# Partner gates by GpSimd and ScalarE, a search split by halves, and owners up to tile 26

**Profile.** One profiled execution on the slowest core, in us unless ns is written; L12 is line 12 of the kernel. 1 busy time (PEld: TensorE's weight loads), 2 busy tenths in 40 slices (PEclk: granted clock), 3 DMA queues, 4 the chain that ended last, 5 costly groups with the idle time before them and its releaser, 6 DMA issues.

```text
span 420.4 us, 5808 instructions; the slowest of 8 cores (416.8 to 420.4 us)
## 1 busy us (share of the span) xinstructions
PE 326.9 (78%) x2324; PEld 155.1 (37%) x2324; DVE 224.1 (53%) x519; ACT 72.9 (17%) x188; POOL 76.6 (18%) x50
## 2 busy tenths in 40 slices
PE   3999999999878899946684744856777778778484
PEld 1344444444334564312131624833232334232132
DVE  4623000000371310130067459797999999999995
ACT  2531000000312300000030140522211102111132
POOL 1000000000000000000005120811352413334880
PEclk9999999999989856986586596978686857675878
DMA  8999999999999999999999999997999999999992
GB/s 230 326 337 337 337 345 342 338 337 345 342 334 338 342 346 337 336 341 342 335 345 327 331 341 348 346 341 270 313 318 355 339 340 344 344 343 329 341 351 94
DMA packets 16827, 137.97 MB, mean 328 GB/s; under 512 B 2573, under 2 KB 2957, under 8 KB 4763
## 3 DMA queue, kind: packets, MB, share of 16 engines
q1 hardware_dynamic: 10832, 75.78, 53.2%
q0 software_dynamic: 5632, 61.45, 42.7%
q10 hardware_dynamic: 336, 0.37, 0.4%
HBM read 145.09 MB, written 0.26 MB: 346 GB/s over the span
## 4 chain that ended last, share of the span: by engine, by line
PE 46%; DVE 19%; DMA 18%; issue 9%; SPq 4%; POOL 2%; ACT 1%; POOLq 0%; DVEq 0%; ACTq 0%
DMA big<-in_w_pq 10%; PE psum L545 7%; PE psum L553 7%; DVE big L1491 6%; SPq L416 4%; PE psum L870 4%; PE psum L512 4%; DMA big<-in_w_wo 4%; PE psum L535 3%; PE psum L711 3%; DMA big<-in_peer_uv,late_rows 3%; PE psum L867 2%; POOL big L437 2%; PE psum L570 2%; PE psum L596 2%
## 5 line engine op out<-in xcount | busy, mean ns | idle before, releaser
L437 POOL DMA_INDIRECT big<-in_peer_uv,rows x28 | 43.6, 1557 | 305.7 <-DVE rows L1439 218.2
L1472 DVE SCALAR_TENSOR_TENSOR big<-big,keep,rows_sb 128x2048 f32<-128x2048 f32 x23 | 53.7, 2348 | 0.0
L1491 DVE SCALAR_TENSOR_TENSOR big<-big,psum 128x2048 f32<-128x2048 f32 x23 | 52.5, 2283 | 1.6 <-PE psum L870 1.5
L923 PE MATMUL psum<-big,hT 128*32 128x384 f32 x248 | 37.4, 686 | 16.9 <-DVE hT L1611 13.7
L870 PE MATMUL psum<-rows_sb,big 32*128 32x512 f32 x184 | 44.8, 891 | 0.0
L777 PE MATMUL psum<-big 128*32 128x256 f32 x256 | 25.4, 542 | 19.2 <-DMA big<-in_w_pq 17.9
L1308 DVE COPY big<-psum 128x512 f32<-128x512 f32 x1 | 0.7, 690 | 71.7 <-PE psum L570 71.7
L553 PE MATMUL psum<-big,hT 128*128 128x512 f32 x64 | 34.9, 626 | 0.0
L545 PE MATMUL psum<-big,hT 128*64 128x512 f32 x128 | 31.7, 641 | 0.0
L867 PE MATMUL psum<-big 32*128 32x128 f32 x46 | 14.8, 412 | 17.9 <-DVE big L1491 16.5
L923 PEld LDWEIGHTS psum<-big,hT 128*32 128x32 f32 x248 | 6.0, 127 | 44.2 <-DVE hT L1611 38.6
(11 more groups left out here) (289 smaller groups left out, 467.7 us busy)
## 6 DMA issues: line engine op xcount, KB each, us to landing
big<-in_w_ch SPq DMA_DIRECT2D x16, 1024.0 KB, 21.8
big<-in_w_wo SPq DMA_DIRECT2D x16, 1024.0 KB, 27.5
big<-in_w_pq SPq DMA_DIRECT2D x16, 1024.0 KB, 33.3
big<-in_w_b SPq DMA_DIRECT2D x8, 1024.0 KB, 19.2
big<-in_w_kvq SPq DMA_DIRECT2D x8, 960.0 KB, 20.0
big<-in_w_uq SPq DMA_DIRECT2D x3, 768.0 KB, 15.6
big<-in_x_all SPq DMA_DIRECT2D x2, 1024.0 KB, 8.9
big<-in_w_uk SPq DMA_DIRECT2D x2, 1024.0 KB, 13.1
```

The source lines that it names most:

```text
L437: pool.indirect_dma_start(o, None, source, bass.IndirectOffsetOnAxis(ap=index, axis=0), bounds_check=pieces * N_KEYS * N_KEYS - 1, oob_is_ ...
L923: mm(out_most[rows_of(j), :], weights_of, v_part(g, j, 0, 3), start=False, stop=False)
L1472: nc.vector.scalar_tensor_tensor(out=junk if owner else slot("u", g), in0=slot("u", g), scalar=1.0 if g < KEPT else keep[:, g:g + 1], in1= ...
L1491: nc.vector.scalar_tensor_tensor(out=slot("u", g), in0=slot("u", g), scalar=1.0, in1=partner_h1, op0=ALU.mult, op1=ALU.mult, accum_out=dot ...
```

**Old kernel.**

- median of 3 runs (range): 421.54 us (421.29 to 422.82)
- profiled execution, its time: 422.24 us
- span of its slowest core, 7: 420.4 us
- spans of the 8 cores: 416.8 to 420.4 us
- read from HBM by that core: 145.09 MB

**Task.**

```python
q = (xb @ w_query).reshape(PEER_BLOCK, PEER_HEADS, 2, D_HALF)
s = jnp.einsum('thcd,ckd->thck', q, sub_keys)
top_s, top_i = lax.top_k(s, PEER_TOPK)
best_s, best_c = lax.top_k(cand, PEER_TOPK)     # cand: all 16 x 16 sums of the two halves
idx = i1 * N_KEYS + i2
g = jax.nn.softmax(best_s, axis=-1)
u = expert_u[idx]
a = jax.nn.gelu(jnp.einsum('thkd,td->thk', u, xb), approximate=False)
return jnp.einsum('thk,thkd->td', g * a, expert_v[idx])
```

**Patch.**

1. `share` no longer picks the partner's gate on VectorE. TensorE spreads the gates of up to four tiles at a time (`spread_gates`), ScalarE copies them to SBUF (`copy_gates`), GpSimd multiplies them by a one-hot (`pick_gates`, after the gathers of tiles 9, 10, 11, 15, 19, ...), and ScalarE's operation that forms the partner's weight scales by the Gelu and sums over the row.
2. The search keeps two sums, for tiles 2 to 15 and 16 to 31. A place looks up its own half's sum, with the other half's added where its own half holds fewer than two places. VectorE makes the two tables, where ScalarE copied one.
3. LAST_OWNER is 26, not 24. The gather of the second moved part, `extra(1)`, waits for `weighed_tiles(LAST_OWNER)` as before.

```diff
@@ -150,7 +150,7 @@
 
 
 
-KEPT, FIRST_OWNER, LAST_OWNER = 9, 2, 24
+KEPT, FIRST_OWNER, LAST_OWNER = 9, 2, 26
 EARLY_TILE = 1
 POOL_TILES = (EARLY_TILE, FIRST_OWNER)
 OWNERS = tuple(range(FIRST_OWNER, LAST_OWNER + 1))
@@ -159,7 +159,9 @@
 N_GROUPS = TILES // GROUP
 OWNER_GROUPS = -(-(N_OWNERS + GROUP - 1) // GROUP)
 KEY1_GROUPS, KEY2_PLACES = 3, 8
-LOOKUP_BANKS = (3, 6, 7, 2)
+LOOKUP_BANKS = (3, 6, 2, 7)
+TABLE_BANKS = (2, 7)
+FIRST_HALF = TILES // 2
...
+        def half_sums(g):
+            n = g // FIRST_HALF
+            return ps[TABLE_BANKS[n]][:, 0:N_KEYS]
+
+        def gates_of(i):
+            return gates_of_group[:, -(-i // GROUP) % 2, token_rows_place(i), :]
+
+        def pairs_of_group(n):
+            mine = owners_of_group(n)
+            return [mine[k:k + 2] for k in range(0, len(mine), 2)]
+
+        def picks_up_to(i):
+            return 1 + (i + 1) // 2
 
...
+            def pick_gates(n):
+                pool.wait_ge(gates_copied, n + 1)
+                for mine in pairs_of_group(n):
+                    lo, k = token_rows_place(mine[0]), len(mine)
+                    earlier = picks_up_to(mine[0]) - 1
+                    if earlier:
+                        pool.wait_ge(gate_picked, earlier)
+                    for i in mine:
+                        g = OWNERS[i]
+                        nc.gpsimd.tensor_scalar(gate_hot[:, i - mine[0], :], iota, partner_f[:, 1, g:g + 1], None, ALU.is_equal
+                                                ).then_inc(gate_hot_ready, 1)
+                    pool.wait_ge(gate_hot_ready, mine[-1] + 1)
+                    theirs = gates_of_group[:, n % 2, lo:lo + k, :]
+                    nc.gpsimd.tensor_tensor(theirs, theirs, gate_hot[:, 0:k, :], ALU.mult).then_inc(gate_picked, 1)
 
...
+                if g in (KEPT, KEPT + 1):
+                    pick_gates(g - KEPT)
+                elif g > KEPT + 1 and g % GROUP == GROUP - 1:
+                    pick_gates(g // GROUP)
...
-                    mm(ps[2][:, 0:N_KEYS], key1_at(g), key2[:, g % KEY2_PLACES, :], start=g == FIRST_OWNER,
-                       stop=g == TILES - 1).then_inc(tabled, 1)
+                    mm(half_sums(g), key1_at(g), key2[:, g % KEY2_PLACES, :], start=g in (FIRST_OWNER, FIRST_HALF),
+                       stop=g in (FIRST_HALF - 1, TILES - 1)).then_inc(tabled, 1)
...
-                    last = mm(lookup(g), key1T[:, g - FIRST_OWNER, :], table, start=True, stop=True)
+                    last = mm(lookup(g), key1T[:, g - FIRST_OWNER, :], first_table if g < FIRST_HALF else second_table,
+                              start=True, stop=True)
...
-                mm(partner_gates, token_rowsT[0:T, i, :], gate_table, start=True, stop=True
-                   ).then_inc(partner_gate_ready, 1)
...
+            def spread_gates(n):
+
+                pe.wait_ge(token_rowsT_copied, n + 1)
+                if n:
+                    pe.wait_ge(gates_copied, n)
+                for i in owners_of_group(n):
+                    at = token_rows_place(i) * P
+                    last = mm(ps[2][:, at:at + P], token_rowsT[0:T, i, :], gate_table, start=True, stop=True)
+                last.then_inc(partner_gates_ready, 1)
 
...
-            pe.wait_ge(table_copied, 1)
+            pe.wait_ge(table_made, 1)
             for m in range(N_GROUPS):
+                if m == LOOKUP_BANKS.index(TABLE_BANKS[0]):
+                    pe.wait_ge(table_made, 2)
                 look_up(m)
...
+            spread_partners(0)
             pe.wait_ge(gate_table_copied, 1)
-            spread_partners(0)
+            spread_gates(0)
...
+                if i == 0 or i % GROUP == 1 and -(-i // GROUP) + 1 < OWNER_GROUPS:
+                    spread_gates(-(-i // GROUP) + 1)
...
-                    act.wait_ge(gate_picked, OWNERS.index(g) + 1)
-                    nc.scalar.activation(partner_weight[:, g:g + 1], acted[:, g, 1:2], ACT.Copy,
-                                         scale=partner_gate[:, g:g + 1]).then_inc(partner_weighed, 1)
+                    picked = gates_of(OWNERS.index(g))
+                    act.wait_ge(gate_picked, picks_up_to(OWNERS.index(g)))
+                    nc.scalar.activation(picked, picked, ACT.Copy, scale=acted[:, g, 1:2],
+                                         accum_out=partner_weight[:, g:g + 1]).then_inc(partner_weighed, 1)
...
-            act.wait_ge(tabled, TILES - FIRST_OWNER)
-            nc.scalar.copy(table, ps[2][:, 0:N_KEYS]).then_inc(table_copied, 1)
...
+            def copy_gates(n):
+                mine = owners_of_group(n)
+                lo, hi = token_rows_place(mine[0]), token_rows_place(mine[-1]) + 1
+                act.wait_ge(partner_gates_ready, n + 1)
+                if n >= 2:
+                    act.wait_ge(partner_weighed, owners_of_group(n - 2)[-1] + 1)
+                nc.scalar.copy(gates_of_group[:, n % 2, lo:hi, :], ps[2][:, lo * P:hi * P].rearrange("p (i n) -> p i n", i=hi - lo)
+                               ).then_inc(gates_copied, 1)
+
...
-                if i >= 2:
-                    dve.wait_ge(gate_picked, i - 1)
-                dve.wait_ge(partner_gate_ready, i + 1)
-                nc.vector.scalar_tensor_tensor(
-                    out=key_distance[:, 2 + i % 2, :], in0=iota, scalar=partner_f[:, 1, g:g + 1], in1=partner_gates,
-                    op0=ALU.is_equal, op1=ALU.mult, accum_out=partner_gate[:, g:g + 1]).then_inc(gate_picked, 1)
...
-            link(nc.vector.memset(id_sum[:, :], 0.0))
+            step(nc.vector.memset(id_sum[:, :], 0.0))
+            dve.wait_ge(tabled, FIRST_HALF - FIRST_OWNER)
+            link(nc.vector.tensor_scalar(first_few, half_sums(0), 2 * ID0, None, ALU.is_lt))
+            dve.wait_ge(tabled, TILES - FIRST_OWNER)
+            link(nc.vector.tensor_tensor(either_table, half_sums(FIRST_HALF), first_few, ALU.mult))
+            nc.vector.tensor_tensor(first_table, either_table, half_sums(0), ALU.add).then_inc(table_made, 1)
+            dve.wait_ge(table_made, 1)
+            link(nc.vector.tensor_scalar(first_few, half_sums(FIRST_HALF), 2 * ID0, None, ALU.is_lt))
+            link(nc.vector.tensor_tensor(either_table, half_sums(0), first_few, ALU.mult))
+            nc.vector.tensor_tensor(second_table, either_table, half_sums(FIRST_HALF), ALU.add).then_inc(table_made, 1)
```

More of the change, by code:

```diff
@@ L202, in build @@
         count_i, count = sb("count_i", [P, N_KEYS + TILES], I32), sb("count", [P, N_KEYS + TILES])
-        id_sum, partner, partner_gate = sb("id_sum", [P, TILES]), sb("partner", [P, TILES]), sb("partner_gate", [P, TILES])
+        id_sum, partner = sb("id_sum", [P, TILES]), sb("partner", [P, TILES])
         lower, higher, paired = sb("lower", [P, TILES]), sb("higher", [P, TILES]), sb("paired", [P, TILES])
@@ L242, in build @@
         token_hot, = reuse(hT[:, 3 * W + J * P + TILES * T:], (N_OWNERS, T))
-        key1T, key1, key2, hot, cand2, pq, h1T, table = reuse(
+        key1T, key1, key2, hot, cand2, pq, h1T, first_table, second_table, either_table = reuse(
             expert_mid, (TILES - FIRST_OWNER, P), (KEY1_GROUPS, GROUP, N_KEYS), (KEY2_PLACES, N_KEYS), (2, TOPK, TOPK),
-            (TOPK * TOPK,), (2 * D_HALF,), (J, P), (N_KEYS,))
+            (TOPK * TOPK,), (2 * D_HALF,), (J, P), (N_KEYS,), (N_KEYS,), (N_KEYS,))
+        first_few, = reuse(pq, (N_KEYS,))
         first_product, = reuse(expert_mid[:, (TILES - FIRST_OWNER) * P:], (D,))
@@ L248, in build @@
         token_rows_end = expert_mid[:, D + N_OWNERS * P:]
-        gate_table = h1T[0:T, 0, :]
+        gates_of_group, = reuse(expert_mid[:, expert_mid.shape[1] - 2 * GROUP * P:], (2, GROUP, P))
         key_distance, = reuse(own_h, (4, N_KEYS))
-        moves = key_distance
-        stayed_mixing, extra_mixing, group_key, group_pair, group_scaled, lane_score = reuse(
+        moves, gate_hot = key_distance[:, 0:2, :], key_distance[:, 2:4, :]
+        stayed_mixing, extra_mixing, group_key, group_pair, group_scaled, lane_score, gate_table = reuse(
             hT[:, 3 * W + J * P + TILES * T + N_OWNERS * T:], (len(MOVED), T), (len(MOVED), T), (LANE_GROUPS,), (3, LANE_GROUPS),
-            (2, LANE_GROUPS), (16,))
+            (2, LANE_GROUPS), (16,), (P,))
+        gate_table = gate_table[0:T]
         lane_skips, lane_key, lane_rank, lane_mate = (lane_score[:, n:n + 1] for n in range(4))
@@ L304, in build @@
         spread_ready = sem("spread_ready")
-        h1_ready, h1_turned, h1T_act, h1T_dve, h1_spread = (sem("h1_ready"), sem("h1_turned"), sem("h1T_act"),
-                                                            sem("h1T_dve"), sem("h1_spread"))
+        h1_ready, h1_turned, h1T_copied, h1_spread = sem("h1_ready"), sem("h1_turned"), sem("h1T_copied"), sem("h1_spread")
         pq_copied, pq_turned, pqT_copied, keyed, sc_copied = (sem("pq_copied"), sem("pq_turned"), sem("pqT_copied"),
@@ L315, in build @@
         tabled, key1_turned, key1T_copied = sem("tabled"), sem("key1_turned"), sem("key1T_copied")
```

(24 more changed lines are left out.)

**Forecast.** It took the DMA engines and VectorE to bound the kernel up to the retrieval's end. With VectorE no longer in the way, 1.7 us less for bytes and 0.7 more for the search gave 1 us less, 420.5 us; range 417.8 to 423.0.

**Effect.** The kernel now needs 0.96% more time.

| | before | changed |
|---|---|---|
| median of 18 runs each, on the same chips (range) | 423.21 us (421.12 to 438.04) | 427.59 us (424.25 to 442.26) |
| ratio | | 1.0096 (95% interval 1.0072 to 1.0121) |
| profiled execution, slowest core | 420.4 us (core 7) | 425.5 us (core 0), time 427.28 us |
| median of the 8 cores' spans | 418.1 us | 419.4 us |
| gathered by a core, mean of 8 | 61.39 MB | 60.78 MB |

What follows compares the result with a forecast made beforehand.

Steps and rivals of the forecast that it cites:

- strongest way to slower: At the last gather issues: GpSimd's picks and the wait for tile 26 delay them 3 us, DMA engines dry, 424.5 us.
- the prediction's opening: Up to the retrieval's end: DMA engines (share near 1) and VectorE run without a gap; both must get shorter.
- VectorE would be 3 us shorter: VectorE in the retrieval: loses 23 gate picks, 8 us; gains two shares with joins, 4.9 us; net 3 us less.
- The 1 us set aside for waits on TensorE: VectorE's waits for partner spreads, with TensorE's fourfold gate spreads ahead of some mixes: about 1 us given back.
- The bytes: Gathers by the DMA engines: 35 more skipped rows, 0.57 MB, at 340 GB/s 1.7 us less.
- The search: Before the gather of tile 9: more VectorE operations around the first lookup, 0.7 us later for it and all behind.
- The tail: Second moved part's gather: no gain; its issue waits for tile 26, two rounds of 4.8 us later, eating most of VectorE's lead.

**Why the prediction was wrong.**

The prediction said 420.5 us, 1 us faster than before, within 417.8 to 423.0, and gave slower by over 0.5% a chance of 0.15. The measured time was 427.59 us, 1.0% above the kernel before beside it. Below, gather n is the gather of tile n, and idle time of the DMA engines is that of 264 to 320 us, mean of the cores, where nothing else is said.

- **The cause.** GpSimd issues the gathers, and the change put the gate picks between them. For tile 3 this closes a ring: gather 10, then the picks, then tile 3's weight and mix, and only then gather 11. Behind gather 11 stands a block, the 6 us of picks for tiles 7 to 10. Gather 12 came 27.7 to 29.2 us after gather 9, not 19.6 to 21.5, at the one time when no later gather is queued. The DMA engines idled 5.3 us a core, not 1.6. With the first five picks given to VectorE and all else as in the change, the idle time was 2.0 us and the kernel took 429.11 us, against 433.55 for the change and 429.75 for the kernel before on the same chip. With those five on VectorE but GpSimd made to wait for them, gather 12 came 33 to 36 us after gather 9, the idle time was 10.1 us and the ratio 1.0219. The loss follows the idle time: 3.7 us more of it went with about 4 us, 8.5 us more with about 9 us. It does not follow VectorE's idle time in the same stretch, which was 2.8 us before, 6.5 us with the change and 4.2 us in that slowest kernel.
- **The step that failed.** The prediction gave GpSimd's picks no price in the likeliest case; with the hold of the gathers they cost about 4 us. It had them only as part of its strongest way to slower, at the last issues and 424.5 us: right in the mechanism (DMA engines running dry behind GpSimd), wrong in the place by 100 us. The row that should have been followed is in the trace of before: gather 10 of its slowest core is issued 11.4 us after gather 9, with GpSimd idle and waiting for tile 2's mix, and the DMA share falls to 0.67 from 286 to 292 us (GpSimd's two issues, then the window, with the DMA share and GB/s last):

```profile
277.84 1.03 POOL L437 DMA_INDIRECT big<-in_peer_uv,rows  x1 [4.28 <-DVE rows L1536]
289.19 0.99 POOL L437 DMA_INDIRECT big<-in_peer_uv,rows  x1 [10.31 <-PE psum L925]
```

```profile
286.00:292.00 6.00, 4.75 (x67) 2.06 (x66) 4.91 (x8) 1.20 (x4) 0.99 (x1) 0.85 0.67 216
```

  That core had no reserve at that point even then, so the prediction's opening, that the DMA engines run without a gap, did not hold for it.
- **VectorE would be 3 us shorter.** It was not. Its busy time, mean of the cores, was 224.0 us before, 225.4 us with the search by halves alone and 225.4 us with the whole change: the picks taken off it and the two shares put on it came to nothing. With the change but owners ending at tile 24 it was 221.0 us, so taking away the picks gave 4.4 us, not 8, and the two owners took 4.4 us of the 4.9 counted (two shares and two joins are 5.1 by the prediction's own rows). Part of the missing gain is in the joins of the weights, which grew from 246 to 291 ns beside the busier GpSimd. On top of that VectorE got a wait of 3.85 us for the first picks. The 1 us set aside for waits on TensorE was put at the wrong engine: that wait fell from 1.5 to 0.2 us.
- **The bytes.** 0.57 MB less was estimated; 0.61 MB less was gathered (61.39 to 60.78 MB), 0.42 of it by the search by halves. This term held. Its 1.7 us did not show: with the first five picks on VectorE, and with the later ones moved two gathers back as well, the ratios were 0.9987 and 0.9993, with intervals from 0.5% faster to 0.3% slower, so the forecast gain of 1 us is neither shown nor excluded.
- **The search.** 0.7 us later was counted. From the start of the last one-hots to the row numbers of gather 9 it took 14.79 us on core 0, not 14.37: 0.42 us more. With the search alone the kernel took 425.24 against 425.15 us.
- **The tail.** The wait for tile 26 came as foreseen (3.28 us on the slowest core, up to 6.78 on others), but no cost of it shows in the changed kernel: the idle time of the DMA engines after 380 us is 2.1 us a core, 2.2 before, and with owners ending at 24 again the kernel took 430.99 against 425.15 us. With the picks given back to VectorE, and owners still up to tile 26, the early gap was gone and the ratio was 1.0077 all the same (425.71 against 422.50 us). There VectorE had 5.2 us more to do than with the search alone and was idle for 0.1 us a core after 380 us; that this is what cost the time is argued, not shown.
- **Why the slowest core shows it most.** The first nine gathers are queued before the search ends; a core whose search ends late has used them up. In the profiled execution of the changed kernel the core with gather 9 at 277.1 us idled 11.4 us early and took 425.5 us, the one at 268.3 us idled 1.6 and took 415.1. The time is that of the slowest core, so the loss counts where it is largest.

What stays open: how much of the loss the ring and the block each bear. Taking away the ring was enough; the block was then harmless on seven of eight cores (1.5 to 2.2 us idle; 4.3 us on the core with gather 12 at 27.4 us). The opposite, the ring kept and the block taken away, was not run. With all picks moved by order alone (ratio 1.0043) both were gone, but the hold moved to gather 10.

**What to carry to other kernels.**

Work given to the engine that issues the gathers is not free, however idle its row looks: for each piece, ask which gather stands behind it in program order and how much is then queued. Look for rings, in which the piece waits behind an issue that itself waits for the stage that the piece feeds. The dangerous place is not the tail but the moment when the queue has been used up, here just after the search, and there it was enough to keep the first five picks on VectorE.

**What the runs showed of the hardware.**

A GpSimd operation that started within a weighing of VectorE (L1531, both tensors in SBUF) was stretched until that was over; one that met only a share (L1544, one tensor in PSUM) was not. The timeline of VectorE and GpSimd on core 0 of the changed kernel, without the accumulator reads:

```profile
300.14 2.28 DVE L1531 SCALAR_TENSOR_TENSOR big<-big,rows_sb 128x2048 f32<-128x2048 f32 x1
300.14 2.86 POOL L469 TENSOR_TENSOR big<-big,own_h 128x256 f32<-128x256 f32 x1
302.35 0.70 DVE L1673 SCALAR_TENSOR_TENSOR hT<-hT,partner_weight 128x32 f32<-128x32 f32 x1
302.97 2.27 DVE L1544 SCALAR_TENSOR_TENSOR big<-big,psum 128x2048 f32<-128x2048 f32 x1
303.10 1.19 POOL L465 TENSOR_SCALAR own_h<-count,partner_f 128x128 f32<-128x128 f32 x2
304.37 0.73 POOL L469 TENSOR_TENSOR big<-big,own_h 128x256 f32<-128x256 f32 x1
305.18 2.28 DVE L1531 SCALAR_TENSOR_TENSOR big<-big,rows_sb 128x2048 f32<-128x2048 f32 x1
305.25 3.17 POOL L453 DMA_INDIRECT big<-in_peer_uv,rows  x1 [0.15 <-PE psum L968]
...
308.73 0.99 POOL L453 DMA_INDIRECT big<-in_peer_uv,rows  x1 [0.30 <-issue]
```

The multiplication took 0.73 us beside a share and 2.86 us when it started with a weighing (300.14), and the join of the weights that started on VectorE before it was over took 0.70 us, not the 0.24 us of the next one (307.39). The issue of a gather took 0.99 us alone, and 3.17 us when it started just behind the start of a weighing, so that it ended 0.96 us after that did. Between 274 and 393 us, on all cores of both kernels, the issues that started 0.13 us or more into a weighing ended 0.85 to 0.98 us after its end; of those that started within 0.1 us of its start most took 0.99 to 1.09 us. The stretched multiplication made the block of picks 6.25 us long (298.85 to 305.10), where the same picks behind gather 10 took 4.1 us. The Trainium skill, page "SBUF — State Buffer", section "Who interferes with whom", says that a VectorE instruction with two SBUF inputs contends with a GpSimd instruction that reads SBUF, and its section "Summary: rules for kernel authors" that the second of the two to issue fully blocks until the first finishes; the trace agrees, with 2.86 against 0.73 us.
